# ScalarE forms the silus alone; the queries' norm, VectorE's steps, the own units and the gates' buffers of a hybrid decoder block are placed anew

**Profiler page.** How to read it: one execution, slowest core, us unless ns; L and a number is a source line. 1 busy time by engine, 2 the same in 40 slices (tenths; PEclk the granted TensorE clock), 3 DMA queues, 4 the chain that set the end, 5 groups by cost and what they waited for, 6 DMA issues and landing times. The chain is left out here.

```text
span 905.4 us, 14288 instructions; the slowest of 8 cores (899.7 to 905.4 us)
## 1 busy us (share of the span) xinstructions
PE 832.2 (92%) x5424; PEld 698.1 (77%) x5424; DVE 522.4 (58%) x1142; ACT 416.1 (46%) x902; POOL 263.9 (29%) x230
## 2 busy tenths in 40 slices
PE   5869998999999899989989999998989899999997
PEld 3538777876878687777868777776868799999996
DVE  6355557467464755755575565558442322398886
ACT  6326543754464366447345644744563220232323
POOL 3522233133221413323142323214210000156553
PEclk9998999999999999999999999999998999999999
DMA  8302111220211032131103113110206838799993
GB/s 244 133 24 94 33 27 34 89 54 24 94 29 30 25 96 48 32 94 30 30 24 94 35 47 70 37 47 1 71 10 185 265 110 265 252 306 321 311 320 115
DMA packets 41555, 93.93 MB, mean 104 GB/s; under 512 B 21776, under 2 KB 24080, under 8 KB 35728
## 3 DMA queue, kind: packets, MB, share of 16 engines
q1 hardware_dynamic: 41488, 93.02, 33.9%
HBM read 91.43 MB, written 1.57 MB: 103 GB/s over the span
## 5 line engine op out<-in xcount | busy, mean ns | idle before, releaser
L332 PE MATMUL psum<-n_hi,w_hi 128*128 128x512 f32 x512 | 230.3, 450 | 15.0 <-DVE n_lo L1293 11.2
L332 PE MATMUL psum<-n_lo,w_hi 128*128 128x512 f32 x512 | 204.2, 399 | 0.0
L332 PE MATMUL psum<-n_hi,w_lo 128*128 128x512 f32 x512 | 204.0, 398 | 0.0
L332 PEld LDWEIGHTS psum<-n_hi,w_hi 128*128 128x128 f32 x512 | 98.3, 192 | 32.1 <-issue 16.7
L277 POOL TENSOR_TENSOR w_lo<-w_raw,w_hi 128x1024 fp32r<-128x1024 f32 x31 | 77.6, 2503 | 147.7 <-ACT w_hi L271 147.7
L332 PEld LDWEIGHTS psum<-n_hi,w_lo 128*128 128x128 f32 x512 | 97.4, 190 | 24.0
L332 PEld LDWEIGHTS psum<-n_lo,w_hi 128*128 128x128 f32 x512 | 98.5, 192 | 14.3 <-issue 2.6
L297 PE MATMUL psum<-n_own,wo 128*128 128x130 f32 (+1 forms) x640 | 83.5, 281 | 9.1 <-PEq L1009 4.8
L297 PEld LDWEIGHTS psum<-n_own,wo 128*128 128x128 f32 x640 | 78.5, 196 | 10.3 <-issue 5.8
L1506 PEld LDWEIGHTS psum<-scratch,ring 128*128 128x128 f32 x704 | 81.8, 191 | 2.0 <-issue 0.5
L1506 PE MATMUL psum<-scratch,ring 128*128 128x130 f32 x704 | 82.2, 275 | 0.3 <-DVE scratch L1652 0.3
(11 more groups left out here) (263 smaller groups left out, 1553.2 us busy)
## 6 DMA issues: line engine op xcount, KB each, us to landing
ring<-w_tail SPq DMA_DIRECT2D x45, 1024.0 KB, 7.3
wo<-w_own SPq DMA_DIRECT2D x40, 512.0 KB, 5.9
w_raw<-w_frame SPq DMA_DIRECT2D x32, 512.0 KB, 3.9
scratch<-x_t SPq DMA_DIRECT2D x16, 256.0 KB, 9.0
blocks_out<-scratch SPq DMA_DIRECT2D x64, 8.0 KB, 1.5
scratch<-blocks_in SPq DMA_DIRECT2D x64, 8.0 KB, 2.1
x_own<-x_t SPq DMA_DIRECT2D x1, 520.0 KB, 13.4
scratch<-blocks_out SPq DMA_DIRECT2D x8, 64.0 KB, 2.2
```

What stands on the lines that cost most here:

```text
L332: mm = pe.matmul(gemm_bank[half], w[U % 2][:, k, :], a[:, k, halves(half)], start=(k == 0 and j == 0), stop=(k == KB - 1 and j == 2))
```

**Timings so far.**

| | before |
|---|---|
| time, median of 3 runs | 907.91 us (906.87 to 939.23) |
| the profiled execution's own time | 907.17 us |
| its span, slowest core | 905.4 us |
| spans of the 8 cores | 899.7 to 905.4 us |
| mean granted clock of TensorE | 0.985 to 0.989 |
| TensorE busy | 832.2 us, 92% |
| VectorE busy | 522.4 us, 58% |
| ScalarE busy | 416.1 us, 46% |
| GpSimd busy | 263.9 us, 29% |
| DMA | 93.93 MB, mean 104 GB/s |

**Reference program.**

```python
def reference(x, ...):
    n1 = rmsnorm(x, norm1_w[l])
    h = n1 @ w_in[l]
    dn_qkv, dn_a, dn_b, dn_gate, sb_qkv, gate_logits = jnp.split(h, SPLIT_IDX, axis=-1)
    dn_qkv = jax.nn.silu(causal_dwconv(dn_qkv, dn_conv_w[l]))        # 4 taps
    dq, dk, dv = jnp.split(dn_qkv, 3, axis=-1)
    dq = l2norm(to_heads(dq, DN_HEADS, DN_HEAD_DIM))
    dk = l2norm(to_heads(dk, DN_HEADS, DN_HEAD_DIM))
    ...
    o_dn = gated_delta_rule(dq, dk, dv, g, beta)                     # S = exp(g) S + k beta (v - ...)^T
    o_dn = rmsnorm(o_dn, dn_norm_w[l]) * jax.nn.silu(dn_gate)
    o_sb = stick_breaking_attention(sq, sk, sv)
    gate_dn, gate_sb = jnp.split(jax.nn.sigmoid(gate_logits), 2, axis=-1)
    mixed = gate_dn * (o_dn @ w_proj_dn[l]) + gate_sb * (o_sb @ w_proj_sb[l])
    x = x + mixed @ w_out[l]
    n2 = rmsnorm(x, norm2_w[l])
    u = causal_dwconv(n2 @ ffn_w_up[l], ffn_conv_w[l])               # 3 taps
    gate, up = jnp.split(u, 2, axis=-1)
    x = x + (jax.nn.silu(gate) * up) @ ffn_w_down[l]
    return rmsnorm(x, norm_f_w)
```

**Change tried.**

- ScalarE forms each silu in one activation, in place; sigmoid, second buffer and GpSimd's multiplication go. The keys' two halves are at slot 28 together, queries and gates at slot 31, the values at slot 3 of the following head.
- The queries' transposition and squares move from the start of a head (slot 1) to slots 38 and 40 of the one before, their logarithm and factor to slots 42 and 43, beside those of the output's norm.
- Taps get slots by hand (a table instead of a start and three that follow), so do the scans, the halo's totals, the row steps (slot 35 instead of 33), the joining of levels on GpSimd and the reading of two projection halves.
- The three own units (queries, gate, attention queries) stand after the tenth of the values' 16 parts instead of after all.
- In the first head the table's sums come at three slots later, in another bank.
- The gates' weights have five buffers: the three of the ring and the two raw buffers of the large units. The first five are loaded ahead, and the last head's transfer of the inverse moves into the second program block.

```diff
@@ -62,8 +62,9 @@
 
     def frame(u):
         return [(u, half, k) for half in (0, 1) for k in range(8)]
-    return (frame(SB_K) + frame(DN_K) + frame(DN_V)
-            + [(DN_Q, None, None), (DN_G, None, None), (SB_Q, None, None)] + frame(SB_V))
+    v = frame(DN_V)
+    return (frame(SB_K) + frame(DN_K) + v[:10]
+            + [(DN_Q, None, None), (DN_G, None, None), (SB_Q, None, None)] + v[10:] + frame(SB_V))
 
...
                  1, 1, 1, 1, 1, 1, 1, 1, 1, 1, 1, 1, 1, 1, 1, 2, 2, 1, 2, 1, 2, 1, 2, 1, 2, 0]
-TURN_SLOT = 32
-ROWS_SLOT = TURN_SLOT + 4
+TURN_SLOT = 31
+ROWS_SLOT = 36
+Q_TURN_SLOT = 38
+V_TURN_SLOT = 7
 PART_SLOT = [t for t, parts in enumerate(PARTS_IN_SLOT) for _ in range(parts)]
 HALF_DONE = {(u, half): t for (u, half, k), t in zip(PARTS, PART_SLOT) if k == 7}
 OWN_DONE = {u: t for (u, half, k), t in zip(PARTS, PART_SLOT) if half is None}
-CONV_START = {(u, half): HALF_DONE[u, half] + 1 for u in (DN_V, DN_K) for half in (0, 1)}
-Q_CONV = max(OWN_DONE[DN_Q] + 1, CONV_START[DN_V, 1] + DN_TAPS)
+
+
+
+TAP_SLOTS = {(DN_K, 0): (12, 13, 14, 15), (DN_K, 1): (16, 17, 18, 19),
+             (DN_V, 0): (30, 34, 42, 43), (DN_V, 1): (33, 43, SLOTS, SLOTS)}
+Q_TAPS = (25, 28, 30, 30)
+
+READ_SLOTS = {(SB_V, 0): 42, (SB_V, 1): 43}
...
     RING = 4
+    GATE_RING = OWN_RING + 2
     DOWN_RING = 3
...
+
+        gate_weights = wo + w_raw
+
+        def gate_landed(g):
+
+            i, used = g % GATE_RING, g // GATE_RING + 1
+            if i < OWN_RING:
+                return own_landed[i], 16 * (FIRST_GATE // OWN_RING + used)
+            return gate_in[i - OWN_RING], 16 * used
+
+        def load_gate(sp, g):
+            if g < OWN_RING:
+                sp.wait_ge(own_done, FIRST_GATE + g - OWN_RING + 1)
+            elif g < GATE_RING:
+                sp.wait_ge(hi_split, BIG_UNITS * HEADS)
+                sp.wait_ge(lo_split, BIG_UNITS * HEADS)
+            else:
+                sp.wait_ge(own_done, FIRST_GATE + g - GATE_RING + 1)
+            sp.dma_start(gate_weights[g % GATE_RING][:, :, :], w_own[FIRST_GATE + g]).then_inc(gate_landed(g)[0], 16)
 
         def splits_at(h, t):
...
+            g = O - FIRST_GATE
+            weights = wo[O % OWN_RING] if g < 0 else gate_weights[g % GATE_RING]
             if ks[0] == 0:
-                pe.wait_ge(own_landed[O % OWN_RING], 16 * (O // OWN_RING + 1))
+                pe.wait_ge(*((own_landed[O % OWN_RING], 16 * (O // OWN_RING + 1)) if g < 0 else gate_landed(g)))
                 if O >= 2:
                     pe.wait_ge(own_read, O - 1)
             for k in ks:
-                mm = pe.matmul(own_bank(O, width), wo[O % OWN_RING][:, k, :], act_rows[:, k, QOWN - width:QOWN],
+                mm = pe.matmul(own_bank(O, width), weights[:, k, :], act_rows[:, k, QOWN - width:QOWN],
                                start=(k == 0), stop=(k == KB - 1))
             if ks[-1] == KB - 1:
...
-        def act_project(act, h, t):
-            for (u, half), done in HALF_DONE.items():
...
-
-        G_SIG = max(OWN_DONE[DN_G] + 2, Q_CONV + 5)
-
-        def silus_before(h, name, half):
-
-            if name == "v":
-                return step(h, SILUS, f"k{half}")
-            return step(h - 1, SILUS, f"v{half}") if h else 0
+        def act_silus(act, h, t):
+            if t == K_SILU:
+                for half in (0, 1):
+                    act.wait_ge(conv_taps, step(h, CONVS, f"k{half}3"))
+                    act.activation(nk[:, halves(half)], nk[:, halves(half)], ACT.Silu).then_inc(silus, 1)
+            if t == QG_SILU:
+                act.wait_ge(q_taps, DN_TAPS * (h + 1))
+                act.activation(nq[:, O0:2 * P], nq[:, O0:2 * P], ACT.Silu).then_inc(silus, 1)
+                act.wait_ge(own_read, own_unit(h, DN_G) + 1)
+                act.activation(ng[h % 2][:, :], ng[h % 2][:, :], ACT.Silu).then_inc(silus, 1)
+
+        def act_value_silus(act, h, t):
+            if t == V_SILU:
+                for half in (0, 1):
+                    act.wait_ge(conv_taps, step(h, CONVS, f"v{half}3"))
+                    act.activation(nv[:, halves(half)], nv[:, halves(half)], ACT.Silu).then_inc(silus, 1)
 
         def normed(v, dst, products, width, signal):
...
                 head = head_of(h, u)
-                if t != done + 1 or head is None:
+                slot = TAP_SLOTS[u, half][0] if u in CONVOLVED else READ_SLOTS.get((u, half), done + 1)
+                if t != slot or head is None:
                     continue
...
                     normed(v, (ng if u == DN_G else nsq)[h % 2][:, :], own_bank(O, OWN), OWN, own_read)
-            for (u, half), first in CONV_START.items():
+            if h < HEADS:
+                for j in range(1, DN_TAPS):
+                    if t == Q_TAPS[j]:
+                        v.wait_ge(own_read, own_unit(h, DN_Q) + 1)
+                        conv_tap(v, nq[:, O0:2 * P], pre_q[:, DN_TAPS - 1 - j:DN_TAPS - 1 - j + OWN], cwt[:, h, 0, :],
+                                 j, q_taps, DN_TAPS * h + j + 1)
+
+        def vec_convolve(v, h, t):
+            for (u, half), slots in TAP_SLOTS.items():
                 y, name, row = CONVOLVED[u]
-                j = t - first
-                if not 1 <= j < DN_TAPS or h == HEADS:
-                    continue
...
-            j = t - Q_CONV
-            if 1 <= j < DN_TAPS and h < HEADS:
...
-                    pool.tensor_tensor(y[:, halves(half)], y[:, halves(half)], sig[:, halves(half)],
-                                       ALU.mult).then_inc(silus, 1)
-            if t == Q_CONV + 4:
-                pool.wait_ge(sigmoids, step(h, SILUS, "q"))
-                pool.tensor_tensor(nq[:, O0:2 * P], nq[:, O0:2 * P], sig_o[:, :], ALU.mult).then_inc(silus, 1)
-            if t == G_SIG:
-                pool.wait_ge(sigmoids, step(h, SILUS, "g"))
-                pool.tensor_tensor(ng[h % 2][:, :], ng[h % 2][:, :], sig_o[:, :], ALU.mult).then_inc(silus, 1)
-
-
-
+                for j in range(1, DN_TAPS):
+                    if t == slots[j]:
+                        if j == 1:
+                            v.wait_ge(gemm_read, 2 * unit(h, u) + half + 1)
+                        at = DN_TAPS - 1 - j + half * HALF
+                        conv_tap(v, y[:, halves(half)], pre[:, at:at + HALF], cwt[:, h, row, :], j, conv_taps,
+                                 step(h, CONVS, f"{name}{half}{j}"))
 
         def first(n):
...
             turn, as_rows = pe_turns(pe)
+            if t == Q_TURN_SLOT:
+                pe.wait_ge(silus, step(h, SILUS, "q"))
+                if h:
+                    pe.wait_ge(delta_vec, step(h - 1, D_DVE, "at"))
             if t == TURN_SLOT:
                 pe.wait_ge(silus, step(h, SILUS, "k1"))
                 if h:
...
@@ -506,32 +518,32 @@
                 pe.wait_ge(own_read, OWN_UNITS * (h + 1))
                 for i in (0, 1):
                     as_rows(z_pair[i], rows[:, 1, :], range(4 * i, 4 * i + 4), early_products)
-            if t == ROWS_SLOT + 3:
+            if t == ROWS_SLOT + 2:
                 for i in (0, 1):
                     pe.wait_ge(early_vec, step(h, E_DVE, f"D{i}"))
                     for q in range(4):
                         mm = pe.matmul(z_pair[i][:, chunk(q)], nk[:, chunk(4 * i + q)], nk[:, chunk(4 * i + q)],
                                        start=True, stop=True)
                     mm.then_inc(early_products, 1)
+            if t == Q_TURN_SLOT:
+                for q in (0, 1):
+                    tr = pe.transpose(dbank[0][:, chunk(2 + q)], nq[:, chunk(q)], identf[:, :])
+                tr.then_inc(early_products, 1)
 
         def pe_delta(pe, h, t):
             turn, as_rows = pe_turns(pe)
...
-                pe.wait_ge(silus, step(h, SILUS, "g"))
                 if h:
-                    pe.wait_ge(delta_vec, step(h - 1, D_DVE, "no"))
                     pe.wait_ge(delta_act, step(h - 1, D_ACT, "lno"))
-                for q in (0, 1):
-                    tr = pe.transpose(dbank[0][:, chunk(q)], nq[:, chunk(q)], identf[:, :])
-                tr.then_inc(delta_products, 1)
-            if t == 5:
-                pe.wait_ge(delta_vec, step(h, D_DVE, "gq"))
+                pe.wait_ge(early_vec, step(h, E_DVE, "gq"))
                 as_rows(dbank[1], rows[:, 0, :], (TB - 2, TB - 1), delta_products)
-            if t == 6:
+            if t == V_TURN_SLOT:
+                pe.wait_ge(silus, step(h, SILUS, "v1"))
                 for i in (0, 1):
                     pe.wait_ge(delta_act, step(h, D_ACT, f"kd{i}"))
                     turn(i, side_bank[i], nv, delta_products)
             if t == 8:
+                pe.wait_ge(early_act, step(h, E_ACT, "sqq"))
...
+                        pe.wait_ge(delta_vec, step(h - 1, D_DVE, "no"))
                     pe.wait_ge(inverse_back, 16 * BLOCKS * (h + 1))
                 else:
                     pe.wait_ge(delta_vec, step(h, D_DVE, f"Y{level - 1}"))
...
                 pe.wait_ge(delta_act, step(h, D_ACT, f"vn{n}"))
```

(146 more changed lines are left out.)

39 lines of the change are left out of this document (14 added, 25 removed).

**Estimate beforehand.** TensorE was taken to bound the kernel, busy 832 of 905.4 us. Gains of 14 us (heads), 5 and 1 us (start) and 7 us (last head), 27 us, less 4 us of new waits: 907.9 - 23, about 885 us, range 867 to 903.

**Outcome.** The edit saved 2.5% of the run time.

| | before | after |
|---|---|---|
| time, median of 4 runs | 907.39 us | 884.14 us |
| ratio, 95% interval | | 0.9752 (0.9726 to 0.9778) |
| span, slowest core | 905.4 us | 884.6 us |
| TensorE busy | 832.2 us | 827.4 us |
| VectorE / ScalarE / GpSimd busy | 522.4 / 416.1 / 263.9 us | 521.0 / 382.5 / 217.7 us |

A forecast was written before the change was run, and what follows sets the result against it.

The forecast's parts named there:

- 14 us from VectorE's placement in the heads: Eight heads: spreading taps, earlier row step, queries' norm in hand-placed steps and moved totals win back about half of 28.6 us.
- 6 us at the start: Start: the product three slots later takes nearly all of the 6.6 us softplus wait, 5 us, plus 1 us of clock.
- 7 us in the last head: Last head: transfer behind the program boundary (4.8 us wait) and five gate buffers (3.9 us wait) give about 7 us back.
- 4 us of new waits: Set against the gains, no place named: work that moves off one slot lands on another, 4 us.
- off the path: Silus leaving GpSimd: claimed to be off the path, with no gain of their own in the sum.
- the grouped silus need no more loads than the sigmoids: ScalarE: silus are grouped, so they need no more table loads of 1.28 us than the sigmoids did.
- The prediction's way to the other side: Recurrence: silus between vnew evictions hold chunk steps by two loads, 2.6 us a head, 18 us over seven; about 912 us.
- half of 28.6 us: Eight heads: waits ending on VectorE, 14.2 us state update S, 9.5 us decay rows, 4.9 us halo factor; 14 us back.
- about half of 9.5 us: Heads: TensorE's wait for the rows of the decays, with the row step put ahead of its use; part of the 28.6 us.
- The 6.6 us: Start: TensorE's wait for the softplus chain, whose product coming three slots later should take nearly all of it, 5 us.
- The 1 us of clock: Start: some of the 0.83 clock in that stretch should be won back, 1 us.

**Why the prediction hit the total and missed most of its steps.**

The forecast was 885 us, and the kernel takes 884.1 us. The sum came out because its errors cancelled, which was luck. It was made of 14 us from VectorE's placement in the heads, 6 us at the start, 7 us in the last head, and 4 us of new waits against them. Measured, the start lost 4.9 us, the last head's two parts gave 4.7 us, and so, by difference, some 23 us came from the heads, where 14 less the 4 had been forecast.

**The main cause was put off the path.** The prediction said that the silus leave GpSimd but are off the path. In fact the largest single piece of the gain that a run shows is that GpSimd no longer multiplies the keys' halves in slots 16 and 20 of each head. There it stretched VectorE: the multiplication of the second half ran beside two scans (3.22 us, against 2.45 us without it), and that of the first half pushed GpSimd's weight subtraction onto a tap (1.49 us, against 0.74 us). Each time the update of the state S stood close behind in VectorE's queue, and TensorE waited 14.2 us for it in all. With nothing changed but the slots of these multiplications and of the sigmoids ahead of them (the keys' to slot 28, and the values' first half from 26 to 30), the kernel took 0.9873 of the time before (0.9846 to 0.9901), 11.5 us less, about half of the change's gain, and the waits for S fell by 10.9 us to 3.3 us. That it is GpSimd and not the sigmoids on ScalarE shows in the kernel before with ScalarE's silus in the old slots and the multiplications gone: the same tap takes 0.74 us and the two scans 2.45 us there too, and of the waits for S 0.4 us are left (the second of each head now stands behind the new wait for a sigmoid, which hides part of it). What the values' first half gives by itself was not measured.

The Trainium skill, "GPSIMD Engine Reference", section "Key points", says that GpSimd shares its SBUF interfaces with VectorE and that VectorE's instructions with two SBUF inputs are among those that contend. The trace agrees for this kernel: the same tap, with two inputs in SBUF, took 0.72 to 0.74 us with GpSimd idle and 1.49 us beside its subtraction. The first tap, whose data input is in PSUM, stayed at 0.72 to 0.75 us in these timelines, beside GpSimd's instructions too.

**That ScalarE forms the silus alone gives nothing by itself.** With the silus on ScalarE in the sigmoids' old slots and nothing else changed, the kernel took 1.0007 of the time (0.9994 to 1.002): the waits for S went, and 12.9 us of waits for the attention's sigmoids came, because a silu between two sigmoids needs a table load of 1.28 us before and behind it (118 loads in the program, before 90). With the keys' silus in slot 28 and the values' first half in slot 30 it took 0.9858 (0.9842 to 0.9874), within the noise of the mere move of the multiplications. The prediction said that the grouped silus need no more loads than the sigmoids. That held for the whole change (67 against 90), but not for this grouping by itself (97): the saving comes with the other moves on ScalarE. The prediction's way to the other side did not come: it feared late vnew evictions, and the 3.7 us of waits for vnew went away.

The Trainium skill, "ScalarE: Activation LUTs", section "Table sets: the hidden batching unit", advises to batch activations by table set; the runs above show it, with sigmoid and silu loading each other out. The Trainium skill, same page, section "What ACT_TABLE_LOAD costs", puts a switch at about 2.66 us, load and drain. On the load the trace agrees, 1.28 us; the drain does not show in it, as one activation ends at 214.96 us, the load starts at 214.98 and the activation behind it at 216.28.

**VectorE's slots by hand, in the chunk recurrence: half of 28.6 us was expected, by spreading taps and scans.** The waits themselves fell by more: for S from 14.2 to 0.4 us, for the halo's factor from 4.9 to none. But most of S was GpSimd's doing, as shown, and with scans and values' taps put back one behind the other the kernel took 0.9738 of the time before (0.9718 to 0.9757), not distinguishable from the 0.9752 of the whole change. That run brings back 8.4 us of waits for S and takes 8 us off those for the rows.

**The rows of the decays: their step was to gain about half of 9.5 us.** They cost 12.1 us after. 7.4 us of that fall in the first head (core 2), where before it was 2.0 us; in the heads behind it the wait did fall, from 7.5 to 4.7 us. The first head has two such waits: 3.5 us, of which 2 us come from the start's sums (next paragraph), and 3.8 us behind two values' taps that the new slots put in front of the row step and that take 3.50 us beside GpSimd's subtraction. With scans and values' taps one behind the other the second wait is gone. It is the main cause's mechanism again, made by the change.

**The start: 6 us of gain expected from moving the table's sums three slots later, 4.9 us of loss measured.** Two errors. The 6.6 us belonged to the transposition (L1186) that stands ahead of the sums, not to the sums' product, which had no wait; reading that line of the kernel would have told. The wait fell only to 4.8 us. And moving the sums put their exponentials and table loads on ScalarE between the squares of the keys and their logarithm, in front of the rows: TensorE stood still 3.5 us there, and 1.5 us with the sums in their old slot. The 1 us of clock did not come either: the granted clock from 60 to 90 us stayed at 0.83. With only the sums back in their old slot the kernel took 0.9705 of the time before (0.9685 to 0.9725), 4.3 us less than the whole change: this part of the change is a loss.

**The last head: 7 us expected, 4.7 us measured.** Both waits went as forecast, 4.8 to 0.8 us at the boundary of the two programs and 3.9 us to none for gate weights. With three gate buffers and the last inverse's transfer ahead of the boundary again, the kernel took 0.9804 of the time before (0.9784 to 0.9824), 4.7 us more than the change. The term was too large because a wait of 2.7 to 4.3 us for the last inverse is new on every core: its transfer, now behind the boundary, lands 1.8 us later on average, and TensorE, which the boundary no longer holds, comes to it earlier.

**What the sum lacked.** The products ahead of a wait, which take 0.40 us and otherwise 0.23 us: in the six full heads of one core waits of 14.8 us went, and 5.4 us more from the wide products, of which these make an estimated 4 us. And the 4 us for new waits, which stood for no wait in particular, were too little: on the slowest core the inverse's wait grew to 11.6 us (5.0 to 9.3 us on the others), and the projections' eviction added 4.6 us.

**What stays open.** After the multiplications' move the six full heads took 475.2 us, with the whole change 467.2 us. The traces show what went in between (waits for the halo's factor, vnew and the rest of S, 4.3 + 3.8 + 3.3 us over the whole program, of which 0.4 us of S are left; against them stand 4.6 us of new waits for the projections' eviction), but not which of the totals' slot, the earlier own units or the queries' norm did it; none of these was undone alone. Why the inverse's wait in the earlier heads grew (up to 2.3 us each) is open too.

**What to carry to other kernels.**

When an engine is late for a critical step, look at what ran on the others at that moment and compare the same instruction's duration with and without company: a helper off the path can be the cause by stretching, not by waiting. Before moving an activation, look which table its neighbours in ScalarE's queue need; a cheaper formula in the wrong slot can cost as much as it frees. And before a wait is put down to a step, read what the waiting line does: two neighbouring steps of one chain are easily taken for each other.

**What the runs showed of the hardware.**

- A convolution tap of 128x512 with both inputs in SBUF took 0.72 to 0.74 us alone and 1.49 us beside a GpSimd instruction with two SBUF inputs (1.91 us with the multiplications moved); in the first head of the kernel after, two taps took 3.50 us together.
- Two VectorE scans of 128x256 took 3.22 us beside two GpSimd instructions, and 2.45 us beside one.
- A wait costs TensorE more than its length: the product in front of it takes 0.40 us instead of 0.23 us, and behind a wait of 5.2 us the granted clock was 0.50 for about 4 us, with eight gate products in 2.07 instead of 1.13 us.
- A table load took 1.28 us, with no further gap before the activation.
